# Token-major head outputs and 128-wide feature tiles in the mixer of a two-layer hybrid encoder

## The edit

Per head outputs are now accumulated with tokens on partitions (three token tiles, two banks each: even and odd heads), squared by ScalarE, summed by VectorE along the row, scaled by VectorE, and turned by 18 transposes into six feature tiles of 128, which VectorE multiplies with gain and gate as it empties them. The gate projections make six tiles of 128 instead of eight of 96, in three weight units. The output projection contracts over eight tiles of 128 and takes four weight units of 256 columns instead of eight of 128. The 16 low-rank columns lie in the unused part of the query tile (rows 48 to 63), so their own projection is gone. The forget projection stands ahead of q and k; the loads of wqk and of the memory tokens are issued after its weights.

```diff
@@ units
-        for key, a, b in (("in", RX, RX + 256), ("in", RGT, RGT + 256), ("in", HF, HF + 256),
-                          ("in", GR + 192, GA + RANK), ("in", HQ, HQ + 256),
+        for key, a, b in (("in", RX, RX + 256), ("in", RGT, RGT + 256), ("in", HF, HF + 256), ("in", HQ, HQ + 256),
...
-                          ("in", GR, GR + 192), ("in", HGT, HGT + 192), ("in", HGT + 192, HGT + 384)):
+                          ("gate", 0, 256), ("gate", 256, 512), ("gate", 512, 768)):
...
@@ loads (SyncE)
+                    if i == 0:
+                        sp.dma_start(wqk[:, 0, :, DK_G:64], w_in[l][:, GA:GA + RANK].rearrange(by_feature, p=P)
+                                     ).then_inc(wqk_in, 16)
             for n, (key, l, a, b) in enumerate(units):
-                if n == 2:
+                if (key, l, a) == ("in", 0, HQ):
+                    load_qk(0)
                     sp.dma_start(mtok[:, :, :], ...).then_inc(mem_in, 16)
...
@@ PE
-                w = next_unit(KD, 256)
-                for j in range(2):
-                    project("rgt", w, P * j, P, hT, T)
-                pe.wait_ge(wqk_in, 128 * (l + 1))
+                for tag in ("rgt", "hf"):
+                    w = next_unit(KD, 256)
+                    for j in range(2):
+                        project(tag, w, P * j, P, hT, T)
+                pe.wait_ge(wqk_in, 144 * (l + 1))
                 for i, tag in enumerate("qk"):
                     for j in range(2):
                         project(tag, wqk[:, i], P * j, P, hT, T)
-                w = next_unit(KD, 256)
-                for j in range(2):
-                    project("hf", w, P * j, P, hT, T)
                 if l == 0:
                     pe.wait_ge(mem_normed, 1)
...
-                w = next_unit(KD, 208)
-                project("ga", w, 192, RANK, hT, T)
-                for j in range(2):
-                    project("gate", w, DV * j, DV, hT, T)
...
                 def gates():
-                    w_ = next_unit(KD, 192)
+                    w_ = next_unit(KD, 256)
                     for j in range(2):
-                        project("gate", w_, DV * j, DV, hT, T)
+                        project("gate", w_, P * j, P, hT, T)
...
-                for g in range(2):
-                    if g:
-                        kv_unit(12, 1)
-                        pe.wait_ge(o_taken, 8 * l + 4)
...
+                def heads_out(t):
+                    t0, rows = TILES[t]
+                    b0 = 4 + 2 * (t % 2)
+                    for h in range(HEADS):
+                        mm(ps[0:rows, b0 + h % 2, DV * (h // 2):DV * (h // 2) + DV], a_full[0:rows, t, h // 2, h % 2, 0:rows],
+                           v_tok[0:rows, t, DV * h:DV * h + DV], h < 2, False)
+                    for c in range(4 * t, min(4 * t + 4, NCH)):
+                        r0 = CH * (c % 4)
+                        for h in range(HEADS):
+                            p0, pr = 64 * (h % 2), h // 2
+                            s = s_all[p0:p0 + 64, c, pr, :] if c < 8 else s_init[p0:p0 + 64, pr, :]
+                            last_ = mm(ps[r0:r0 + CH, b0 + h % 2, DV * pr:DV * pr + DV], ql_t[p0:p0 + 64, pr, CH * c:CH * c + CH],
+                                       s, False, h >= HEADS - 2)
+                    last_.then_inc(o_ready, 1)
+
+                heads_out(0)
+                heads_out(1)
+                kv_unit(12, 1)
+                pe.wait_ge(on_ready, 3 * l + 1)
+                heads_out(2)
+                kv_unit(13, 3)
+
+                for j in range(GT):
+                    b = open_bank("ot")
+                    for t, (t0, rows) in enumerate(TILES):
+                        if j == 0:
+                            pe.wait_ge(on_ready, 3 * l + t + 1)
+                        last = nc.tensor.transpose(ps[:, b, t0:t0 + rows], o_n[0:rows, t, P * j:P * j + P], ident[0:rows, 0:rows])
+                    close_bank(last)
+
+                for i in range(4):
+                    w = next_unit(KD, 256)
                     for j in range(2):
-                        last = mm(ps[:, b, 0:T], w[:, 8 + j, :], la[:, j, :], False, j == 1)
-                    close_bank(last)
+                        b = open_bank("out")
+                        for k in range(KD):
+                            if i == j == 0 and k < GT:
+                                pe.wait_ge(dve_emptied, emptied("ot", GT * l + k))
+                            last = mm(ps[:, b, 0:T], w[:, k, P * j:P * j + P], o_t[:, k, :] if k < GT else la[:, k - GT, :],
+                                      k == 0, k == KD - 1)
+                        close_bank(last)
@@ ACT
                 for j in range(2):
+                    b = take("hf")
+                    f(e_t[:, 2 + j, :], ps[:, b, 0:T], ACT.Tanh, scale=0.5).then_inc(act_emptied, 1)
+                for j in range(2):
                     b = take("q")
+                    if j == 0:
+                        f(gaT[32:64, :], ps[32:64, b, 0:T], ACT.Copy)
...
+                def head_squares(t):
+                    ...
+                    f(osq[0:rows, t, :].rearrange("p (a n) -> p a n", a=2), ps[0:rows, 4 + 2 * (t % 2):6 + 2 * (t % 2), 0:4 * DV],
+                      ACT.Square).then_inc(osq_ready, 1)
+
+                def head_rstd(t):
+                    ...
+                    link(f(ors[0:rows, t, :], ors[0:rows, t, :], ACT.Ln, scale=1.0 / DV, bias=epsc[0:rows, 0:1]))
+                    f(ors[0:rows, t, :], ors[0:rows, t, :], ACT.Exp, scale=-0.5).then_inc(ors_ready, 1)
+
+                head_squares(0)
+                head_squares(1)
+                head_rstd(0)
+                head_rstd(1)
+                kv_copy(12, 1)
+                head_squares(2)
+                kv_copy(13, 1)
+                head_rstd(2)
                 kv_copy(14, 2)
@@ DVE
+                head_sums(0)      # tensor_reduce of osq over each head's 96 columns
+                head_sums(1)
+                head_norm(0)      # two tensor_tensor: ps times ors into o_n, even and odd heads
+                head_norm(1)
+                head_sums(2)
+                head_norm(2)
                 dve.wait_ge(gate_silu, l + 1)
...
+                for j in range(GT):
+                    col = 3 * l + j if j < 3 else 6 + 3 * l + j - 3
+                    b = take("ot")
+                    V.scalar_tensor_tensor(out=o_t[:, j, :], in0=ps[:, b, 0:T], scalar=par2[:, col:col + 1], in1=gate[:, j, :],
+                                           op0=ALU.mult, op1=ALU.mult).then_inc(dve_emptied, 1)
```

More of the change, by code:

```diff
@@ L25 @@
 HEADS = 8
+GT = 6
 PAIRS = 4
@@ L81, in dense_units @@
                 units.append((key, l, 256 * j, 256 * j + 256))
-        for d in range(KD):
-            units.append(("out", l, P * d, P * d + P))
-        for key in ("wq", "wo"):
+        for key in ("out", "wq", "wo"):
             for j in range(4):
@@ L100, in chunk_plan @@
     for l in range(LAYERS):
-        plan += [("rx", "A")] * 2 + [("rgt", "A")] * 2 + [("q", "A")] * 2 + [("k", "A")] * 2
-        plan += [("hf", "A")] * 2 + ([("mem", "A")] * 4 if l == 0 else []) + [("ga", "A")] + [("gate", "A")] * 2 + [("hq", "A")] * 2
+        plan += [("rx", "A")] * 2 + [("rgt", "A")] * 2 + [("hf", "A")] * 2 + [("q", "A")] * 2 + [("k", "A")] * 2
+        plan += ([("mem", "A")] * 4 if l == 0 else []) + [("hq", "A")] * 2
         plan += [("v", "A")] * 12 + [("gate", "A")] * 6
         plan += [("kv", "A")] * 5
-        plan += [("kdt", "A")] * 3 + [("kv", "A")] * 8
-        plan += [("oss", "A")] * 4 + [("kv", "A")] + [("oss", "A")] * 4 + [("kv", "A")] * 2
+        plan += [("kdt", "A")] * 3 + [("kv", "A")] * 11
+        plan += [("ot", "V")] * GT
         plan += [("out", "V")] * 8
@@ L178, in layer_program @@
         par2 = sb("par2", [P, 20])
-        wa2 = sb("wa2", [RANK, LAYERS, 256])
+        wa2 = sb("wa2", [64, LAYERS, 256])
         wri = sb("wri", [P, 2, 2, P])
@@ L185, in layer_program @@
         att = sb("att", [P, 3, 16])
+        ors = sb("ors", [P, 3, HEADS])
         epsc = sb("epsc", [P, 1])
@@ L198, in layer_program @@
         ql_t = view(ring, UP + 5760, PAIRS, T)
-        osq = view(ring, UP + 3456, HEADS, T)
+        osq = view(ring, UP, 3, HEADS * DV)
+        o_n = view(ring, UP + 3456, 3, HEADS * DV)
         a_full = view(ring, UP + 6912, 3, 4, 2, P)
@@ L221, in layer_program @@
         v_tok = view(low, 0, 3, HEADS * DV)
-        o_t = view(low, 2304, HEADS, T)
+        o_t = view(low, 2304, GT, T)
         a_comp = view(low, 2304, 2, 3, 4, CH)
         kd_tok = view(low, 2304 + 768, 3, 512)
-        gate = view(low, 4608, HEADS, T)
+        gate = view(low, 4608, GT, T)
         la = view(low, 6912, 2, T)
@@ L431, in layer_program @@
                 tag, m = {RX: ("rx", 2), RGT: ("rgt", 2), HF: ("hf", 2), HQ: ("hq", 2)}.get(a, (None, 0))
[L432 to L436, removed]
+                if tag is None:
+                    tag, m = "v", 3
```

(123 more changed lines are left out.)

28 lines of the change are left out of this document (7 added, 21 removed).

## The computation

```python
h = rms_norm(x, W['norm_mix'][l])
gq, gk, gv, gr, ga, hq, hf, hi, hgate, rx, rgate = jnp.split(h @ W['w_in'][l], points, axis=-1)
# widths: 192 192 384 384 16 | 256 256 384 384 | 256 256
o_gla, sg = gla_mixer(...)     # 4 heads, key 48, value 96: head_rms(o, onorm) * silu(gr)
                               # its decay: log_sigmoid(ga @ wa2 + ba) / 16
o_hg, sh = hgrn2_mixer(...)    # 4 heads, key 64, value 96: head_rms(o, onorm) * silu(hgate)
o_rg, sr, sc = rglru_mixer(...)  # width 256
x = x + jnp.concatenate([o_gla, o_hg, o_rg], axis=-1) @ W['w_out'][l]
# head_rms: o * rsqrt(mean(o*o over the head's 96) + eps), times a gain per feature
```

## The kernel as it stood

| | before |
|---|---|
| median of 3 | 1682.66 us (1682.48 to 1686.01) |
| span of the profiled execution (no own time of it is on record; the three runs lie beside it above) | 1683.3 us |
| mean granted TensorE clock | 0.989 |
| PE busy | 1650.8 us (98%) |
| PE weight loads busy | 1331.5 us (79%) |
| DVE busy | 1097.7 us (65%) |
| ACT busy | 925.3 us (55%) |
| PE share of the chain that ended last | 93% |

### Profiler output for the unedited kernel

One profiled execution on the slowest core, in us unless ns is written; L12 is line 12 of the kernel. 1 busy time (PEld: TensorE's weight loads), 2 busy tenths in 40 slices (PEclk: granted clock), 3 DMA queues, 4 the chain that ended last, 5 costly groups with the idle time before them and its releaser, 6 DMA issues.

```text
span 1683.3 us, 27361 instructions
## 1 busy us (share of the span) xinstructions
PE 1650.8 (98%) x11137; PEld 1331.5 (79%) x11137; DVE 1097.7 (65%) x1128; ACT 925.3 (55%) x991; POOL 109.1 (6%) x158
## 2 busy tenths in 40 slices
PE   7999999999999999999999999999999999999997
PEld 5787989899999778898987776777777777777765
DVE  5255525455554315542545888888888888888897
ACT  1334533454433213453346777777877777777775
POOL 4000200030000100021003000000000000000110
PEclk9999999999999999999999999999999999999999
DMA  9623436145455962334537999999999999999991
GB/s 261 222 89 116 139 102 211 51 159 175 157 154 156 237 220 93 127 122 138 176 118 292 400 372 395 372 396 374 379 383 375 369 377 387 379 363 377 377 381 62
DMA packets 290142, 422.16 MB, mean 251 GB/s; under 512 B 25212, under 2 KB 179992, under 8 KB 290056
## 3 DMA queue, kind: packets, MB, share of 16 engines
q1 hardware_dynamic: 264352, 384.33, 66.1%
q10 hardware_dynamic: 18824, 18.95, 3.3%
q0 software_dynamic: 6880, 17.63, 2.9%
HBM read 390.41 MB, written 30.46 MB: 250 GB/s over the span
## 4 chain that ended last, share of the span: by engine, by line
PE 93%; ACT 2%; DVE 2%; DMA 1%; SPq 1%; issue 1%; ACTq 0%; DVEq 0%
PE ps L711 91%; ACT ring L1273 1%; PE ps L1184 1%; SPq L515 1%; DMA wqk<-in_w_in_dram 1%; PE ps L998 0%; DVE dw_lo L1689 0%; DMA ring<-in_ffd_w_dram 0%; ACT low L1273 0%; PE ps L1149 0%; ACT kvw_hi L1273 0%; PE ps L930 0%; DVE att L1991 0%; ACT L1273 0%; DMA ring<-in_gla_ba_dram 0%
## 5 line engine op out<-in xcount | busy, mean ns | idle before, releaser
L2116 DVE TENSOR_TENSOR w_lo<-ring,w_hi 128x2048 fp32r<-128x2048 f32 x264 | 603.3, 2290 | 84.0 <-ACT w_hi L1273 79.1
L1273 ACT ACTIVATE w_hi<-ring 128x2048 fp32r<-128x2048 f32 x264 | 505.4, 1917 | 130.0 <-PE ps L711 129.9
L711 PE MATMUL ps<-w_hi,hg_hi 128*96 128x512 f32 (+1 forms) x768 | 290.4, 378 | 1.6 <-DVE low L2183 1.6
L711 PE MATMUL ps<-w_hi,hg_lo 128*96 128x512 f32 (+1 forms) x768 | 288.7, 376 | 0.0
L711 PE MATMUL ps<-w_lo,hg_hi 128*96 128x512 f32 (+1 forms) x768 | 287.0, 374 | 0.0
L1689 DVE TENSOR_TENSOR dw_lo<-ring,dw_hi 128x2048 fp32r<-128x2048 f32 (+1 forms) x54 | 113.0, 2093 | 106.7 <-ACT dw_hi L1273 106.7
L711 PEld LDWEIGHTS ps<-w_hi,hg_hi 128*96 128x96 f32 x768 | 124.0, 161 | 46.0 <-DVE w_lo L2116 2.1
L711 PEld LDWEIGHTS ps<-w_hi,hg_lo 128*96 128x96 f32 x768 | 124.0, 161 | 45.0
L711 PEld LDWEIGHTS ps<-w_lo,hg_hi 128*96 128x96 f32 x768 | 124.3, 162 | 43.2
L1273 ACT ACTIVATE dw_hi<-ring 128x2048 fp32r<-128x2048 f32 (+1 forms) x54 | 94.6, 1753 | 109.8 <-PE ps L711 87.1
L711 PE MATMUL ps<-h_hi,dw_hi 128*128 128x288 f32 x480 | 143.4, 299 | 0.0
(11 more groups left out here) (311 smaller groups left out, 2564.4 us busy)
## 6 DMA issues: line engine op xcount, KB each, us to landing
ring<-in_moe_w_dram SPq DMA_DIRECT2D x264, 1024.0 KB, 7.8
ring<-in_ffd_w_dram SPq DMA_DIRECT2D x22, 1024.0 KB, 5.2
ring<-in_ffd_w_dram SPq DMA_DIRECT2D x16, 704.0 KB, 4.4
ring<-in_w_in_dram SPq DMA_DIRECT2D x14, 768.0 KB, 4.3
moe_in_rows<-low ACTq DMA_DIRECT2D x3, 3072.0 KB, 13.8
moe_out_rows<-low ACTq DMA_DIRECT2D x3, 3072.0 KB, 14.0
ring<-in_w_in_dram SPq DMA_DIRECT2D x8, 1024.0 KB, 7.9
ring<-in_xa_wk_dram SPq DMA_DIRECT2D x8, 1024.0 KB, 4.8
```

The costliest lines, as they stand in the source:

```text
L711: return nc.tensor.matmul(out, lhsT, rhs, start=first, stop=last)
L1273: return nc.scalar.activation(out, in_, func, **kw)
L2116: V.tensor_tensor(view(w_lo, off, SLOT), view(ring, moe_slot(u) * SLOT, SLOT), view(w_hi, off, SLOT).bitcast(F32), ALU.subtract).then_inc( ...
```

## Forecast, written ahead of the run

PE was taken to bound the kernel through both layers' mixer stages. From 1682.7 us: -46.6 matmuls, +5 transposes, -2 state products, +2 handshake and evictions, +4 start of layer 0, giving 1645 us, between 1636 and 1654.

## Measured

The kernel now needs 3.1% less time.

| | before | changed |
|---|---|---|
| median | 1683.88 us (1682.48 to 1686.01, 4 runs) | 1631.93 us (1630.57 to 1633.49, 4 runs) |
| ratio to before, 95% interval | | 0.9691 [0.9671, 0.9711] |
| profiled execution: span | 1683.3 us | 1628.9 us (its own time 1630.57 us) |
| PE busy | 1650.8 us | 1592.6 us |
| mean granted TensorE clock | 0.989 | 0.995 |

The change made the kernel 52 us faster, 3.1%.

The account below looks back on a forecast made before the run.

Parts of the forecast that it names:

- 48 x 0.485 = 23.3 us per layer: Gates, low-rank tile, head sums and output projection: 48 matmuls of 0.485 us dropped per layer, 46.6 us in two layers.
- Eighteen transposes, about 2.6 us: Turning the head outputs: eighteen added transposes per layer cost about 2.6 us, 5 us in all.
- Pairs overlap ... minus 1 us per layer: State products of the head outputs: 72 matmuls moving 96 columns instead of 32 overlap in pairs, about 5.6 us.
- Handshake and evictions, 1 us per layer: The handshake before the third token tile and the turned tiles' evictions may cost 1 us per layer.
- near +4 us net, with some clock loss after it: Start of layer 0: exposed memory norm idles PE about +7.5 us, less the hidden 2.75 us wait for wqk.
- way to the other side: Half clock over gate and head stretches (30 us), state products not overlapping (+6 us per layer): about 1688 us; slower 0.02.

## Looking back

### Why the prediction was right in its side and missed in its size

The main cause of the gain, as forecast, is PE work taken off a path that PE alone sets: 48 matmuls of 288 columns per layer, 0.485 us each. That makes 46.6 us of the 54.4 by which the profiled executions differ. With gates, turned head outputs and output projection put back on eight tiles of 96 and the rest of the change kept, the kernel took 1669.7 us, and the four stretches of the trace that hold the mixers were 33.9 us longer (in each layer 32 of the 48 matmuls, 15.5 us, and six more transposes, about 0.9 us). With the low-rank columns projected once more by themselves, the eight matmuls took 3.99 us per layer from their start to the next instruction's, although they load only 32 columns; eight with 96 or 128 took 3.88 us. The eight ones-matmuls (3.9 us per layer) were not tried alone; their rows are simply gone.

What the forecast missed are two terms of its sum: the clock, which had none, and the small products, set at 2 us. Point by point, as the prediction put it:

- **"48 x 0.485 = 23.3 us per layer" of matmuls gone.** Right. The gate stretch of layer 0 is 11.8 us shorter for 11.6 forecast, the output projection 7.7 for 7.8.
- **"Eighteen transposes, about 2.6 us".** 3.2 us from the first to what follows, 6.4 us in all where the sum has 5: 1.4 us too low.
- **"Pairs overlap ... minus 1 us per layer" for the state products, and nothing for the block products.** This is one of the two steps that failed. The saving is there, but the size is off: at full clock all these products of a layer went from 13.3 to 9.8 us, 3.5 instead of 1. Half of it is the state products (each head's running state against the decayed queries), 6.3 to 4.6 us. Their price was taken as three times that of the levels (72 products of 64 rows and 32 columns that make the scores inside a block), 26 ns each by evictions of ACT; the levels' own row has 1.68 us from its start to the next, 23 ns each, and a state product of 96 columns then took 59 ns and not 78. With only the operands exchanged back, the 32 state products of a token tile took 2.83 us instead of 1.89, which makes 1.9 us per layer. The other half is the block products, 7.0 to 5.2 us, which the sum put at nothing, and it does not need the exchange: with only the loops of the kernel before reordered, so that 32-row products no longer stand among 128-row ones, 24 records took 2.63 instead of 3.48 us, 1.7 us per layer.
- **"Handshake and evictions, 1 us per layer".** Not seen as a wait: the trace has none of PE on the head norm or the turned tiles. Some 0.4 to 0.6 us per layer that the rows of this stretch do not assign are left in its place.
- **The start of layer 0, "near +4 us net, with some clock loss after it".** Right: +4.5 us to the end of the memory's transposes (its own terms, 7.5 less 2.75, make 4.75). The new wait for the memory norm is 8.25 us, the wait of 2.75 us for the query and key weights (wqk) is gone. But putting the old order back gained nothing (1632.57 against 1631.93 us), as the wait for wqk was then 6.0 us.
- **The clock, left out of the sum.** The second step that failed, and the larger: the sum has no term for it. The prediction named some clock loss after the new idle, and used the clock otherwise only for its way to the other side. The profiled execution of before lost 15.0 us of busy PE time at half clock, that of the changed kernel 3.5: 11.5 us. 8.5 of them lay around the head outputs, where stretches of 10 to 13 us of the trace of before stand at 0.77 to 0.89. The rows of before that the forecast read already showed it: the same 64 state records took 3.18 us in the first group of heads and 2.91 us in the second, with a granted clock of 0.83 from the first of them to the end of that group and of 1.00 over the second. With the operands alone exchanged back, a granted clock of 0.54 came back behind the products of layer 0, but not of layer 1, and the whole trace lost 13.1 us; the mean clocks of the four runs are 0.989 to 0.992, all below the 0.993 to 0.995 of the changed kernel. That speaks for the new products as what keeps the clock up. It is not shown: only one execution was profiled, most of its further loss lies in other stages, and with the low-rank projection added and the new products kept the mean clocks were 0.991 to 0.994 too. Why the clock falls less often stays open.

The Trainium skill, TensorEngine Tiling (Array Packing), says in Performance Considerations to exchange the loaded and the streamed operand where only 32 columns stream, so that four column tiles may work side by side. The trace agrees in direction, with 1.89 against 2.83 us, 1.5 times, though three times the columns stream. The same page of the Trainium skill says in Key Properties that a change of tiling mode drains the engine, while a change of tile does not. If 32 rows count as another mode than 128, grouping the row sizes saves time by that rule, and the reordered loops agree, with 0.85 us for six fewer changes of size among 24 records, 0.14 us each; that they are drains, no trace shows.

The sum of the traces: -46.6 (matmuls) -7.0 (products) +6.4 (transposes) +5.0 (idle before the memory's transposes less the wqk wait) -11.5 (clock) gives -53.7; measured -54.4. Without the clock it is 42 to 43 us. The runs bear this out without a trace. Those of the kernel before lie between 1677.1 us (mean clock 0.994) and 1691.5 us (0.987) on one chip, those of the changed kernel between 1630.6 (0.995) and 1633.5 us (0.993). At the same mean clock of 0.994 the kernel before took 1677.0 to 1678.5 us (three runs) and the changed one 1632.8 us (one run), 44 to 46 us apart. So 6 to 8 of the 52 us between the medians are a clock that now falls less often, fewer than the 11.5 of the two profiled executions.

### What to carry to other kernels

Where PE is busy through a stage, count its matmuls by streamed columns: here a matmul of 288 columns took 0.485 us with 96 or 128 columns loaded and 0.50 us with 32, so cutting features at 128 instead of at the head's size is worth one matmul in four of the padded ones, and a few stray columns belong in a neighbour's spare ones. For many small products, try which operand is loaded (here 1.89 against 2.83 us), and group products of the same row count (2.63 against 3.48 us). Before summing, read the granted clock of the stretch that a change rewrites, and give its loss a term of its own, as it can change with an edit that does not aim at it: a projection of 3.9 us per layer, put in elsewhere, cost 13.4 us in all, and about 4 us of that were half clock.

### What the runs showed of the hardware that was not expected

- 24 block-product records of the same shapes took 3.48 us with a 32-row product after every two 128-row ones, and 2.63 us grouped (order of banks changed with it).
- 32 products of 64 rows took 2.83 us with 96 columns loaded and 32 streamed, and 1.89 us with 32 loaded and 96 streamed.
- Eight products of 32 rows in a row took 1.47 us with 32 columns streamed (operands exchanged back) and 1.43 us with 96, 0.18 us each either way.
- The granted clock fell to 0.50 (1.2 GHz) with PE busy before and in it (the state products of 32 streamed columns before, then 5.28 of 5.28 us between the two groups of heads), not only after waits.
- The same kernel's runs on one chip differ by 14 us (1677.1 to 1691.5), and their mean granted clock, 0.994 in the shortest and 0.986 to 0.989 in the five longest, goes with it.
